# A third split place for the weight units at the head of each normalised stage

## What was changed

The third unit of the mixer stage (both layers), of the FFN stage (layer 0) and of the PLE gate stage (both layers) gets a `hi` and a `lo` tile of its own, in memory that is free at that time. ScalarE splits it behind the root of the norm and ahead of the norm's `h_hi` copies (in layer 0's mixer and PLE stages behind those copies); GpSimd follows it. `raw_slot` and `slot` are counted apart, since the third unit uses a slot of `w_raw` and none of `w_hi` and `w_lo`. The wait of the third split is one unit looser (`back=2`); those of the others are unchanged. The first turn of the FFN and PLE loops is peeled off. The diff:

```diff
@@ -315,6 +315,10 @@
 
 
         h_hi, h_lo = at("h_hi", [P, KC, T], F32R, at_h), at("h_lo", [P, KC, T], F32R, at_h + 16384)
+        extra_at = {"mix": at0 + 16384, "ffn": at0 + 53248, "ple": at0 + 16384}
+        w_split = {stage: (at(f"x_hi_{stage}", [P, KC * P], F32R, extra_at[stage]), at(f"x_lo_{stage}", [P, KC * P], F32R, extra_at[stage] + 4096))
+                   for stage in extra_at}
+        w_split |= {s: (w_hi[:, s, :], w_lo[:, s, :]) for s in range(2)}
         pt = at("pt", [P, 10 * P], F32, at2)
         q_d = at("q_d", [P, 3, T], F32, at2 + 5120)
         k_d = at("k_d", [P, 3, T], F32, at2 + 11264)
@@ -711,19 +715,22 @@
         def _(pool):
             t = Tallies(sems)
             pool.nop().then_inc(lo_done, CREDIT)
-            slot = [0]
-
-            def split_lo(n, width):
+            raw_slot, slot = [0], [0]
+
+            def split_lo(n, width, extra=None):
 
                 pool.wait_ge(hi_done, t.hi_done.next())
-                s = slot[0]
-                nc.gpsimd.tensor_tensor(w_lo[:, s, 0:n * width], w_raw[:, s, 0:n * width],
-                                               w_hi[:, s, 0:n * width].bitcast(F32), ALU.subtract).then_inc(lo_done, t.lo_done.inc())
-                slot[0] = 1 - s
+                raw = raw_slot[0]
+                hi, lo = w_split[extra or slot[0]]
+                nc.gpsimd.tensor_tensor(lo[:, 0:n * width], w_raw[:, raw, 0:n * width],
+                                               hi[:, 0:n * width].bitcast(F32), ALU.subtract).then_inc(lo_done, t.lo_done.inc())
+                raw_slot[0] = 1 - raw
+                if not extra:
+                    slot[0] = 1 - slot[0]
 
             for l in range(DEPTH):
-                for _ in range(8):
-                    split_lo(KC, P)
+                for n in range(8):
+                    split_lo(KC, P, "mix" if n == 2 else None)
 
                 pool.wait_ge(negd_ready, t.negd_ready.next())
                 pool.dma_start(k_all[HD:HD + 1, :, :], scan[:, 1, :]).then_inc(negd_landed, 16)
@@ -741,8 +748,10 @@
                 with turns(pool, KC // 2, {t.hi_done: 2, t.lo_done: 2}):
                     split_lo(KC, P), split_lo(KC, P)
                 if l % 2 == 0:
-                    with turns(pool, 2, {t.hi_done: EXPERT_UNITS, t.lo_done: EXPERT_UNITS}):
-                        with turns(pool, FB, {t.hi_done: 2, t.lo_done: 2}):
+                    for half in range(2):
+                        if half == 0:
+                            split_lo(KC, P), split_lo(KC, P), split_lo(KC, P, "ffn"), split_lo(KC, P)
+                        with turns(pool, FB if half else FB - 2, {t.hi_done: 2, t.lo_done: 2}):
                             split_lo(KC, P), split_lo(KC, P)
                         with turns(pool, KC // 2, {t.hi_done: 2, t.lo_done: 2}):
                             split_lo(FB, P), split_lo(FB, P)
@@ -782,8 +791,10 @@
                                 for n, rows_to in enumerate((first_tok, second_tok)):
                                     pool.indirect_dma_start(rows_to[:, b, :], None, y_rows[:, :], bass.IndirectOffsetOnAxis(ap=dest[:, n, b:b + 1], axis=0))\
                                         .then_inc((tok_landed0, tok_landed1, tok_landed2, tok_landed3)[b], 16)
-                ahead = l % 2
-                with turns(pool, KC // 2 - ahead, {t.hi_done: 2, t.lo_done: 2}):
+                if l % 2 == 0:
+                    split_lo(KC, P), split_lo(KC, P)
+                split_lo(KC, P, "ple"), split_lo(KC, P)
+                with turns(pool, KC // 2 - 2, {t.hi_done: 2, t.lo_done: 2}):
                     split_lo(KC, P), split_lo(KC, P)
@@ -818,14 +829,16 @@
 
                 n, width = len(cols), dst.shape[0]
                 for i, (c, k) in enumerate(cols):
-                    wh, wl = w_hi[:, s, c:c + width], w_lo[:, s, c:c + width]
+                    wh, wl = (part[:, c:c + width] for part in w_split[s])
                     nc.tensor.matmul(dst, wh, hi[:, k, :], start=(first and i == 0), stop=False)
                     nc.tensor.matmul(dst, wh, lo[:, k, :], start=False, stop=False)
                     matmul = nc.tensor.matmul(dst, wl, hi[:, k, :], start=False, stop=(last and i == n - 1))
                 return matmul
 
-            def next_unit():
+            def next_unit(extra=None):
                 pe.wait_ge(lo_done, t.lo_done.next())
+                if extra:
+                    return extra
                 s = slot[0]
                 slot[0] = 1 - s
                 return s
@@ -1062,7 +1075,7 @@
                         pe.wait_ge(q_ready, t.q_ready.now())
                         product(ps[:, 0, :], next_unit(), block_cols(KC), h_hi, h_lo).then_inc(unit_done, t.unit_done.inc())
                         pe.wait_ge(k_ready, t.k_ready.now())
-                    product(ps[:, 1, :], next_unit(), block_cols(KC), h_hi, h_lo).then_inc(unit_done, t.unit_done.inc())
+                    product(ps[:, 1, :], next_unit(None if j else "mix"), block_cols(KC), h_hi, h_lo).then_inc(unit_done, t.unit_done.inc())
                     t.q_ready.add(), t.k_ready.add()
                 pe.wait_ge(fz_taken, t.fz_taken.next())
                 pe.wait_ge(kr_copied, t.kr_copied.next())
@@ -1137,13 +1150,18 @@
                         pe.wait_ge(alo_ready, t.alo_ready.now())
                         first_units((0, 1))
                         t.sig_ready.add(), t.alo_ready.add()
-                    with turns(pe, FB - 1 if half == 0 else FB, {t.lo_done: 2, t.unit_done: 2, t.sig_ready: 1, t.alo_ready: 1}):
+                    def gate_up(extra=None):
                         pe.wait_ge(sig_ready, t.sig_ready.now())
-                        product(ps[:, 0, :], next_unit(), block_cols(KC), h_hi, h_lo).then_inc(unit_done, t.unit_done.inc())
+                        product(ps[:, 0, :], next_unit(extra), block_cols(KC), h_hi, h_lo).then_inc(unit_done, t.unit_done.inc())
                         t.sig_ready.add()
                         pe.wait_ge(alo_ready, t.alo_ready.now())
                         product(ps[:, 1, :], next_unit(), block_cols(KC), h_hi, h_lo).then_inc(unit_done, t.unit_done.inc())
                         t.alo_ready.add()
+
+                    if half == 0:
+                        gate_up("ffn")
+                    with turns(pe, FB - 2 if half == 0 else FB, {t.lo_done: 2, t.unit_done: 2, t.sig_ready: 1, t.alo_ready: 1}):
+                        gate_up()
 
                     with turns(pe, KC // 2, {t.lo_done: 2, t.unit_done: 2, t.x_upd: 2}):
                         for s in range(2):
@@ -1346,11 +1364,15 @@
                     t.root_ready.add()
                 first_units((2, 3))
                 t.x_upd.add(2)
-                with turns(pe, KC // 2 - 1, {t.lo_done: 2, t.unit_done: 2, t.x_upd: 2}):
-                    for s in range(2):
+                def gate_pair(extra=None):
+                    for n in range(2):
                         pe.wait_ge(x_upd, t.x_upd.now(back=1))
-                        product(ps[:, 2 + s, :], next_unit(), block_cols(KC), h_hi, h_lo).then_inc(unit_done, t.unit_done.inc())
+                        product(ps[:, 2 + n, :], next_unit(None if n else extra), block_cols(KC), h_hi, h_lo).then_inc(unit_done, t.unit_done.inc())
                         t.x_upd.add()
+
+                gate_pair("ple")
+                with turns(pe, KC // 2 - 2, {t.lo_done: 2, t.unit_done: 2, t.x_upd: 2}):
+                    gate_pair()
                 pe.wait_ge(x_upd, t.x_upd.now())
                 t.sig_ready.add(KC)
             norm_total()
@@ -1395,19 +1417,21 @@
             act.nop().then_inc(out_ready, CREDIT)
             act.nop().then_inc(silu_ready, CREDIT)
             landed = [t.w_landed0, t.w_landed1]
-            slot = [0]
+            raw_slot, slot = [0], [0]
             A = nc.scalar.activation
 
-            def split_hi(dmas=1, n=KC * P):
-
-
-
-                s = slot[0]
-                landed[s].add(16 * dmas)
-                act.wait_ge(landed[s].sem, landed[s].now())
-                act.wait_ge(unit_done, t.hi_done.now(back=1))
-                A(w_hi[:, s, 0:n], w_raw[:, s, 0:n], ACT.Copy).then_inc(hi_done, t.hi_done.inc())
-                slot[0] = 1 - s
+            def split_hi(dmas=1, n=KC * P, extra=None):
+
+
+
+                raw = raw_slot[0]
+                landed[raw].add(16 * dmas)
+                act.wait_ge(landed[raw].sem, landed[raw].now())
+                act.wait_ge(unit_done, t.hi_done.now(back=2 if extra else 1))
+                A(w_split[extra or slot[0]][0][:, 0:n], w_raw[:, raw, 0:n], ACT.Copy).then_inc(hi_done, t.hi_done.inc())
+                raw_slot[0] = 1 - raw
+                if not extra:
+                    slot[0] = 1 - slot[0]
 
             def square(k, s):
@@ -1580,11 +1604,13 @@
                 last_layer = l == DEPTH - 1
                 t.norm_mm.add()
                 root(7, D)
+                if l:
+                    split_hi(extra="mix")
```

(29 more changed lines are left out.)

## The program it belongs to

```python
def rmsnorm(x, gain):
    xf = x.astype(jnp.float32)
    y = xf * lax.rsqrt(jnp.mean(xf * xf, axis=-1, keepdims=True) + NORM_EPS)
    return (y * gain.astype(jnp.float32)).astype(x.dtype)
...
for i in range(DEPTH):                       # DEPTH = 2
    h = rmsnorm(x, mix_norm[i])
    proj = h @ w_in[i]                       # 1024 -> fq, fk, fv, fz, dq, ..., gates
    ...                                      # three attentions, gated merge, w_out
    h = rmsnorm(x, ffn_norm[i])
    if i % 2 == 0:
        x = x + swiglu(h, w_ffn_gate[j], w_ffn_up[j], w_ffn_down[j])
    else:
        x = x + moe_swiglu(h, w_router[j], w_exp_gate[j], w_exp_up[j], w_exp_down[j])
    g = jax.nn.sigmoid(rmsnorm(x, ple_norm[i]) @ w_ple_gate[i])
    x = x + g * (p[i] @ w_ple_proj[i])
return rmsnorm(x, final_norm)
```

## Where the time went without the edit

| what | value |
|---|---|
| time, median of 3 runs | 2311.54 us (2311.09 to 2311.95) |
| the profiled execution: its time / its span | 2313.63 us / 2311.8 us |
| TensorE matmul busy | 2145.8 us (93%) |
| VectorE / ScalarE / GpSimd busy | 786.7 / 714.7 / 549.2 us |
| GpSimd `w_lo` (L720), 211 units | 515.4 us, 2443 ns each |
| ScalarE `w_hi` (L1409), 211 units | 242.4 us, 1150 ns each |
| matmuls of L822 waiting for GpSimd `w_lo` | 9.1 us in 3 waits, longest 3.2 us |
| matmuls of L822 waiting for VectorE `x` of L2377 | 11.3 us in 4 waits, longest 4.3 us |
| mean granted TensorE clock | 0.967 |

### One profiled run, no edit

How to read it: one execution, slowest core, us unless ns; L and a number is a source line. 1 busy time by engine, 2 the same in 40 slices (tenths; PEclk the granted TensorE clock), 3 DMA queues, 4 the chain that set the end, 5 groups by cost and what they waited for, 6 DMA issues and landing times.

```text
span 2311.8 us, 29933 instructions
## 1 busy us (share of the span) xinstructions
PE 2145.8 (93%) x10992; PEld 1754.6 (76%) x10993; DVE 786.7 (34%) x1526; ACT 714.7 (31%) x1144; POOL 549.2 (24%) x257
## 2 busy tenths in 40 slices
PE   5999899998999999879998999988999999999857
PEld 3766467876888887657664678768999999999845
DVE  6553631255220224573546312551101111111144
ACT  4433444333651332543334433331000000000034
POOL 1322123433443443223221234411000000000012
PEclk8999999999999999989999999988999999999979
DMA  4311112332332332213211133226899999989722
GB/s 106 83 46 48 42 42 71 97 91 82 91 105 86 93 108 90 64 48 82 55 44 37 46 82 95 87 92 178 235 262 250 247 239 245 264 234 246 201 75 72
DMA packets 513135, 275.03 MB, mean 119 GB/s; under 512 B 22294, under 2 KB 505110, under 8 KB 513058
## 3 DMA queue, kind: packets, MB, share of 16 engines
q1 hardware_dynamic: 508770, 259.30, 41.6%
q0 software_dynamic: 4288, 14.71, 2.0%
HBM read 264.51 MB, written 9.44 MB: 119 GB/s over the span
## 4 chain that ended last, share of the span: by engine, by line
PE 81%; DVE 7%; issue 5%; ACT 4%; DMA 1%; POOL 1%; DVEq 0%; ACTq 0%; POOLq 0%; SPq 0%
PE ps L1185 25%; PE ps L822 15%; PE ps L824 15%; PE ps L823 15%; PE ps L899 3%; PE ps L874 3%; PE ps L886 2%; DVE rstd L1892 1%; DVE tmp L2375 1%; POOL w_lo L720 1%; ACT w_hi L1409 1%; DVE tmp L1908 1%; DMA x_tok<-in_x_dram 1%; PE ps L963 0%; DVE h_lo L1902 0%
## 5 line engine op out<-in xcount | busy, mean ns | idle before, releaser
L720 POOL TENSOR_TENSOR w_lo<-w_raw,w_hi 128x1024 fp32r<-128x1024 f32 (+3 forms) x211 | 515.4, 2443 | 1130.8 <-ACT w_hi L1409 1130.8
L822 PE MATMUL ps<-h_hi,w_hi 128*128 128x512 f32 x1240 | 516.2, 416 | 68.7 <-DVE h_lo L1902 36.3
L824 PE MATMUL ps<-h_hi,w_lo 128*128 128x512 f32 x1240 | 491.9, 397 | 0.0
L823 PE MATMUL ps<-h_lo,w_hi 128*128 128x512 f32 x1240 | 491.7, 397 | 0.0
L1409 ACT ACTIVATE w_hi<-w_raw 128x1024 fp32r<-128x1024 f32 (+1 forms) x211 | 242.4, 1150 | 580.7 <-PE ps L824 580.6
L822 PEld LDWEIGHTS ps<-h_hi,w_hi 128*128 128x128 f32 x1240 | 239.6, 193 | 136.3 <-issue 67.0
L1185 PE MATMUL ps<-hg,ring_a 128*128 128x160 f32 x2048 | 287.4, 301 | 1.0 <-DVE hg L2299 1.0
L1185 PEld LDWEIGHTS ps<-hg,ring_a 128*128 128x128 f32 x2048 | 282.8, 191 | 1.2 <-issue 1.1
L824 PEld LDWEIGHTS ps<-h_hi,w_lo 128*128 128x128 f32 x1240 | 237.7, 192 | 52.0
L823 PEld LDWEIGHTS ps<-h_lo,w_hi 128*128 128x128 f32 x1240 | 238.8, 193 | 50.0 <-issue 5.7
L2281 DVE TENSOR_TENSOR ga<-silu,ps 128x160 f32<-128x160 f32 x88 | 28.2, 321 | 357.3 <-PE ps L1185 357.3
(11 more groups left out here) (271 smaller groups left out, 2630.1 us busy)
## 6 DMA issues: line engine op xcount, KB each, us to landing
w_raw<-in_w_in_dram SPq DMA_DIRECT2D x92, 512.0 KB, 3.7
ring_a<-in_w_exp_gate_dram SPq DMA_DIRECT2D x64, 512.0 KB, 4.9
ring_a<-in_w_exp_up_dram SPq DMA_DIRECT2D x64, 512.0 KB, 4.8
ring_b<-in_w_exp_down_dram SPq DMA_DIRECT2D x32, 704.0 KB, 6.5
ring_a<-in_w_exp_down_dram SPq DMA_DIRECT2D x32, 704.0 KB, 7.9
ring_b<-in_w_exp_gate_dram SPq DMA_DIRECT2D x24, 512.0 KB, 5.7
ring_b<-in_w_exp_up_dram SPq DMA_DIRECT2D x24, 512.0 KB, 5.5
w_raw<-in_w_ffn_gate_dram SPq DMA_DIRECT2D x22, 512.0 KB, 3.8
```

The source lines that it names most:

```text
L720: nc.gpsimd.tensor_tensor(w_lo[:, s, 0:n * width], w_raw[:, s, 0:n * width], w_hi[:, s, 0:n * width].bitcast(F32), ALU.subtract).then_inc( ...
L822: nc.tensor.matmul(dst, wh, hi[:, k, :], start=(first and i == 0), stop=False)
L823: nc.tensor.matmul(dst, wh, lo[:, k, :], start=False, stop=False)
L824: matmul = nc.tensor.matmul(dst, wl, hi[:, k, :], start=False, stop=(last and i == n - 1))
```

## Forecast, written ahead of the run

TensorE was taken to bound the kernel (busy 93%). FFN, PLE, mixer and clock terms summed as 2311.5 - 3.3 - 3.0 + 3.6 + 1.6 = 2310.4 us; predicted 2310.5 us, range 2304.5 to 2316.

## Measured

The edit hardly moved the run time (-0.33%).

The kernel after takes 2304.07 us (median of 9 runs, 2302.26 to 2307.58) for 2311.84 us of the kernel before in the same comparison (9 runs, 2309.80 to 2314.99). The ratio is 0.9967 with a 95% interval of 0.9957 to 0.9977, so it is faster by 0.33%, 7.8 us by the medians. The profiled executions differ by 6.0 us (span 2305.8 for 2311.8 us).

A forecast was written before the change was run, and what follows sets the result against it.

The forecast's parts named there:

- The failed step: PLE gate stage, both layers: only ScalarE's 1.06 us and a short GpSimd collision leave the chain, 1.5 us each, 3.0 together.
- The FFN step: Layer 0's FFN, gap ahead of unit 3: 1.9 us won plus some 1.4 us of half-clock matmuls, 3.3 us.
- The mixer step: Mixer, both layers: unit 6 later behind splits on VectorE's scan, 3.6 us lost, plus 1.6 us for a lower clock.
- The forecast's slower rival: TensorE about 6 us ahead of mixer unit 6, half clock after, FFN half-clock kept: 2316.5 us; slower by over 0.2%: 0.20.
- The faster rival: Mixer: the third collision misses VectorE's scan, about 2306 us; chance of faster by over 0.2%: 0.29.

## Review

### Why the prediction was wrong

Forecast were 2310.5 us, between 2304.5 and 2316 us, and most likely no change that counts; measured were 2304.07 us, faster by 0.33% and 0.4 us below the range. The direction of each stage was right, and the size of one was far off.

**The main cause of the measured gain** is the two PLE gate stages: 10.7 of the 15 us that the FFN and PLE stages win in the profiled executions (5.0 us in layer 0, 5.7 in layer 1). It is made of two things that pay only together in full. First, TensorE's gap ahead of the third unit shrinks from 4.33 to 1.67 us, and the clock doesn't fall behind it; behind the long gap the third unit ran 8 to 10 matmuls at half clock (0.63 us each for 0.39). Second, the peeled first turn takes ScalarE's two table loads (1.28 us each) out of every further turn, which makes a turn 11.26 us long and not 12.7. With the peel alone, the gap left as it was, the kernel took 2312.4 us for 2312.7: without its loads ScalarE only waited 2.0 us for the slow third unit. With the short gap and the loads brought back by a small square root in ScalarE's idle time it took 2309.3 us for 2313.2, and the PLE stages 76.0 and 63.5 us for 73.5 and 60.7. So about half of the PLE gain is the gap's and about half the loads', and most of the loads' half is there only because unit 3 no longer runs at half clock: while it does, taking the loads away shortens the next two turns by 0.9 and 1.4 us, and by 2.9 us once it doesn't.

**The failed step** is the one for the PLE stage: that only ScalarE's 1.06 us and a short GpSimd collision leave the chain, 1.5 us per stage. It was 5.0 and 5.7. It kept the sigmoid's table load on the chain ahead of unit 3; in the trace after, the load stands right behind the norm's last copy, 7 us ahead of the sigmoid. With it the chain is 2.56 us shorter (1.06 + 1.28 + 0.22 of collision), and the gap measures 2.66 less. And it put the loop's later turns at nothing, though the chain of work that ended last in the kernel before has two loads per turn on it there, and the diff took one turn out of the loop; these loads are worth 2.5 us in layer 0 and 2.8 in layer 1. It also left out the half clock behind the 4.33 us, though the same forecast had counted it for the FFN. By itself that omission is small: over the two turns from the stage's second sigmoid to its sixth the half clock costs 0.1 us while the loads stand, and 2.1 and 1.6 us once they are gone. The Trainium skill (ScalarE: Activation LUTs, What ACT_TABLE_LOAD costs) gives about 1283 ns for the load, which the trace shows to the ns. It adds some 1380 ns of drain per switch; there the measurement differs, as in the kernel before the split ended at 957.12 us, the load ran from 957.14 to 958.42 and the sigmoid started at 958.43.

**The FFN step**, 1.9 us for the gap and 1.4 for the half clock behind it, was right in kind and short by 1.1 us: 4.4 us measured for 3.3. The gap of 3.21 us closed wholly and the half-clock stretch behind it went. That this stretch was there to be won is partly luck of the profiled execution: with the first turns peeled alone the same gap, 3.27 us, had no half-clock matmul behind it, and the stage took 378.2 us for 379.4. The forecast had left 1.3 us of gap, for the Silu's table load, by the same mistake. That the loads also left the FFN's loop is worth nothing: with all of them put back the stage took 375.0 us as without. A cost of 0.6 us was not foreseen: GpSimd's early split held VectorE's first two products of the norm.

**The mixer step** held. Forecast was that the mixer's unit 6 (the third query block, which waits until VectorE has copied the second) starts at 71.0 us in layer 0, behind three splits that fall on the scan (the prefix sum ahead of that copy), and about 1.7 us later than before in layer 1, and a loss of 5.2 us for both layers with the half clock; the trace has unit 6 at 70.81 us in layer 0 and 2.5 us later than before in layer 1 (41.9 us behind the reciprocal for 39.4), 6 and 8 matmuls at half clock behind a wait of 5.87 us in both layers, and the two stages are 3.1 and 5.2 us longer in the profiled executions, 2.4 and 2.2 us as means over three kernels each. Measured up to a nearer landmark, the reciprocal inside the stage, the same means differ by 5.5 us for both layers together. With the mixer's place alone undone the kernel took 2299.0 us for 2312.7. With the place kept and the one copy that unit 6 waits for moved into the middle of the scan it took 2287.7 us for 2312.7, so the place no longer loses once nothing slower stands between the early unit and the next. What the moved copy would win without the place was not measured.

Not settled is how much of the mixer's loss is the later unit 6 and how much the clock, as these stages vary by up to 3.5 us between executions of like code.

**The rivals.** The forecast's slower rival, 2316.5 us, needed TensorE about 6 us ahead at unit 6 in the mixer, half clock behind that, and the FFN's half-clock stretch kept. The first two came true, the third didn't, and this time lay outside the stated range of up to 2316 us. The faster rival, about 2306 us, needed the third split to miss the scan; it hit the scan's last copy, which took 2.31 us for 0.28. The measured time came by neither of them.

### What to carry to other kernels

A work item made ready early pays up to the next wait: look on the timeline for what TensorE will wait for then, and move that too, or the gap only moves and may grow, as here from 3.0 to 5.9 us, with half-clock matmuls behind it. Where ScalarE changes functions in a loop, look at its table loads turn by turn: a loop entered with another function's table may load twice in each turn, and here one turn peeled off ahead of the loop took them all out. (A small activation of the right function ahead of the loop may do the same; no run here shows it.) Two costs that hide each other (loads here, half-clock matmuls there) show little when one is taken away alone, so try both together before either is called free.

### What the runs showed of the hardware

- Behind the gaps of 4.3 to 5.9 us ahead of unit 3 (PLE, kernel before and peel alone) or unit 6 (mixer, the kernel after and the two with the loads put back), ten in all, 6 to 13 matmuls ran at half clock, 0.63 us for 0.39, from the first or second one on. Gaps of 3.0 to 3.3 us did it in some executions only, at the same place in like code: of the eight ahead of unit 3 in the mixer and FFN stages of the kernel before, of that with the peel alone and of that with the mixer's place undone, five were followed by 8 to 14 half-clock matmuls and three by none (2.97, 2.95 and 3.27 us). Behind gaps of 1.1 to 1.7 us ahead of a unit in the PLE stages (eight in the kernel after and that with the loads in idle time) no matmul ran at half clock.
- The reciprocal of 128x512 values took 3.35 us with a GpSimd split running beside it for 2.34 us (layer 1's mixer, kernel after), as without one: it isn't held. The multiplication of two SBUF tiles that follows is. In the kernel after the FFN's split began later than those of the other stages, behind the embedding's two copies, and ran over the reciprocal's end:

```profile
554.38 2.34 POOL L725 TENSOR_TENSOR x_lo_ffn<-w_raw,x_hi_ffn 128x1024 fp32r<-128x1024 f32 x1 [1.99 <-ACT x_hi_ffn L1431]
555.88 2.05 DVE L1945 SCALAR_TENSOR_TENSOR tmp<-x,gains,rstd 128x512 f32<-128x512 f32 x2
```

  The pair of multiplications took 2.05 us for 1.42 elsewhere and ended the norm's first block 0.64 us later, measured from the reciprocal's start (6.38 us to the first matmul for 5.74 before).
- VectorE's scaled copy of 64x512 values from PSUM to SBUF ran beside a GpSimd split in 0.68 us, as without one, while its copy of 6x2 values within SBUF took 2.25 us beside a split for 0.16 without.
